# Expert jobs in plain float32 on four column groups, fed by a ring of 112 KB in large pieces

**Profiler page.** The page is one execution under the profiler, slowest core; times in us unless marked ns, Lnnn a source line. Parts: engine busy times, 40 slices in busy tenths (PEclk is TensorE's granted clock), DMA queues, the critical chain, the costliest instruction groups (busy, mean ns, idle before and its releaser), DMA issues.

```text
span 1458.9 us, 19214 instructions
## 1 busy us (share of the span) xinstructions
PE 1442.7 (99%) x6982; PEld 1189.6 (82%) x6982; DVE 1142.1 (78%) x841; ACT 970.2 (66%) x820; POOL 110.0 (8%) x186
## 2 busy tenths in 40 slices
PE   9999999999999999999999999999999999999998
PEld 7857888888998888888888888888888888888886
DVE  5756445545555798989898899989898999888997
ACT  5445444334566677777787787787777778777775
POOL 3002000001000540010010010010001001000001
PEclk9999999999999999999999999999999999999999
DMA  8709555553643599999999999999999999999995
GB/s 263 273 1 331 196 179 173 197 192 115 217 145 116 183 382 384 362 394 383 364 383 394 363 371 397 369 362 399 383 353 388 388 369 376 392 371 364 383 380 189
DMA packets 177458, 445.88 MB, mean 306 GB/s; under 512 B 8770, under 2 KB 19074, under 8 KB 161284
## 3 DMA queue, kind: packets, MB, share of 16 engines
q1 hardware_dynamic: 173440, 431.56, 81.4%
q0 software_dynamic: 3968, 13.69, 2.7%
q10 hardware_dynamic: 4, 0.01, 0.0%
HBM read 437.33 MB, written 7.90 MB: 305 GB/s over the span
## 4 chain that ended last, share of the span: by engine, by line
PE 91%; DVE 3%; ACT 3%; issue 2%; DMA 0%; ACTq 0%; POOL 0%; DVEq 0%
PE psum L485 27%; PE psum L487 27%; PE psum L486 27%; PE psum L608 2%; PE psum L1070 2%; ACT w_hi L1252 2%; DVE w_lo L1670 1%; PE psum L444 1%; PE psum L467 1%; PE psum L797 0%; PE psum L788 0%; PE psum L474 0%; PE psum L721 0%; PE psum L1102 0%; PE psum L855 0%
## 5 line engine op out<-in xcount | busy, mean ns | idle before, releaser
L1670 DVE TENSOR_TENSOR w_lo<-raw,w_hi 128x2048 fp32r<-128x2048 f32 x378 | 861.9, 2292 | 180.2 <-ACT w_hi L1252 179.0
L1252 ACT ACTIVATE w_hi<-raw 128x2048 fp32r<-128x2048 f32 x378 | 724.6, 1919 | 270.4 <-PE psum L487 270.3
L485 PE MATMUL psum<-w_hi,x_hi 128*128 128x512 f32 (+2 forms) x1216 | 476.7, 392 | 2.9 <-DVE w_lo L1670 2.6
L487 PE MATMUL psum<-w_hi,x_lo 128*128 128x512 f32 (+2 forms) x1216 | 470.0, 386 | 0.0
L486 PE MATMUL psum<-w_lo,x_hi 128*128 128x512 f32 (+2 forms) x1216 | 469.3, 386 | 0.0
L485 PEld LDWEIGHTS psum<-w_hi,x_hi 128*128 128x128 f32 x1216 | 228.4, 188 | 50.2 <-DVE w_lo L1670 5.5
L487 PEld LDWEIGHTS psum<-w_hi,x_lo 128*128 128x128 f32 x1216 | 228.3, 188 | 46.1
L486 PEld LDWEIGHTS psum<-w_lo,x_hi 128*128 128x128 f32 x1216 | 228.7, 188 | 43.0
L485 PE MATMUL psum<-w_hi,h_hi 128*128 128x512 f32 x576 | 225.3, 391 | 0.0
L487 PE MATMUL psum<-w_hi,h_lo 128*128 128x512 f32 x576 | 224.2, 389 | 0.0
L486 PE MATMUL psum<-w_lo,h_hi 128*128 128x512 f32 x576 | 224.1, 389 | 0.0
(11 more groups left out here) (276 smaller groups left out, 971.8 us busy)
## 6 DMA issues: line engine op xcount, KB each, us to landing
raw<-in_l_w_gate SPq DMA_DIRECT2D x126, 1024.0 KB, 7.3
raw<-in_l_w_up SPq DMA_DIRECT2D x126, 1024.0 KB, 7.6
raw<-in_l_w_down SPq DMA_DIRECT2D x126, 1024.0 KB, 7.2
raw<-in_l_w_in SPq DMA_DIRECT2D x10, 1024.0 KB, 6.4
raw<-in_l_w_out SPq DMA_DIRECT2D x8, 1024.0 KB, 5.9
raw<-in_l_w_in SPq DMA_DIRECT2D x6, 768.0 KB, 14.2
raw<-in_l_w_mem_kv SPq DMA_DIRECT2D x4, 1024.0 KB, 5.9
ys<-xn SPq DMA_DIRECT2D x4, 512.0 KB, 8.5
```

The lines of the kernel that those rows point to most:

```text
L485: pe.matmul(out, x[0], w[0], start=first, stop=False, skip_group_check=True)
L487: return pe.matmul(out, x[1], w[0], start=False, stop=last, skip_group_check=True)
L1252: act.activation(w_hi[:, m % CUT, :], raw[:, n % RAW, :], ACT.Copy).then_inc(hi_ok, 1)
L1670: dve.tensor_tensor(w_lo[:, m % CUT, :], raw[:, n % RAW, :], w_hi[:, m % CUT, :].bitcast(F32), ALU.subtract).then_inc(lo_ok, 1)
```

**Timings so far.**

| | us |
|---|---|
| median of 3 runs | 1460.51 (1460.16 to 1460.75) |
| span of the profiled execution | 1458.9 |
| PE busy | 1442.7 (99%) |
| DVE busy | 1142.1 (78%) |
| ACT busy | 970.2 (66%) |

**Computes.**

```python
SEQ, D_MODEL, D_FF, N_EXPERTS, TOP_K = 256, 1024, 3584, 8, 2

def swiglu(x, w_gate, w_up, w_down):
    return (jax.nn.silu(x @ w_gate) * (x @ w_up)) @ w_down

def moe_swiglu(x, w_router, w_gate, w_up, w_down):
    ...
    logits = jnp.matmul(xt, w_router, preferred_element_type=jnp.float32)
    top_vals, top_idx = lax.top_k(logits, TOP_K)
    top_w = jax.nn.softmax(top_vals, axis=-1)
    gates = jnp.sum(jax.nn.one_hot(top_idx, N_EXPERTS, dtype=jnp.float32) * top_w[..., None], axis=1)
    out = jnp.zeros((B * S, D), jnp.float32)
    for e in range(N_EXPERTS):
        y = swiglu(xt, w_gate[e], w_up[e], w_down[e]).astype(jnp.float32)
        out = out + gates[:, e:e + 1] * y
```

**Patch.** The high and low parts are gone from the expert jobs: the pieces are multiplied as they land, in plain float32. The rows of a job are at most 96, in three groups (g) of 32. For each, four matmuls have the same 32 rows as stationary operand, write the four column groups of the array (psum partitions 0-31, 32-63, 64-95, 96-127), and each moves a quarter of the piece's columns (384 or 512). The hidden values are multiplied by DVE and turned by one DVE transpose in blocks of 32 x 32. The hidden dimension is taken in two blocks, 1536 and 2048, where it was seven of 512. The weights of a job come in 46 pieces: the gate and up pieces are 128 rows of 1536 or 2048 columns (768 KB and 1 MB), the down pieces 1 MB. They go through a ring of 28672 columns (112 KB in each partition), which lies over the storage of raw, w_hi, w_lo, x_hi and x_lo; a load waits until PE has done with the piece under it, and in the first job until the raw buffer is free or the second mixer's last product is done. The first six jobs are written out one after the other, the rest run in a loop, the last one apart. An expert chosen by more than 96 tokens gets a second job, by more than 192 a third.

```diff
-CAP = P
-MAX_JOBS = NE + NE // 2 - 1
+CAP = 96
+MAX_OVER = 2 * S // (CAP + 1)
+MAX_JOBS = NE + MAX_OVER
 NJ = MAX_JOBS + 1
 SLOTS = 2 * S
...
+G = 32
+NGRP = CAP // G
+QUAD = P // G
+FB_E = (1536, 2048)
+FF_E = (0, 1536)
+RING = 28672
...
+        act_e = memb[:, :, :].rearrange("p t d -> p (t d)")
+        hid_e = work[:, 0:1536]
+        y_low = work[:, 1536:2048]
+        turned_e = [reg_a[:, 0:NGRP * FB_E[0] // QUAD], reg_b[:, 0:NGRP * FB_E[1] // QUAD]]
+        picked = reg_a[:, 1152:1152 + KD * CAP].rearrange("p (k s) -> p k s", k=KD)
...
+            def source(self, e):
+                lo, hi = FF_E[self.blk], FF_E[self.blk] + FB_E[self.blk]
+                if self.kind == "d":
+                    c = FB_E[self.blk] // P
+                    rows_of = t["l1_w_down"][bass.ds(e, 1), lo:hi, :].rearrange("e (p c) n -> p (e c) n", c=c)
+                    return rows_of[:, 2 * self.i:2 * self.i + 2, :]
+                w = t["l1_w_gate" if self.kind == "g" else "l1_w_up"]
+                return w[bass.ds(e, 1), self.i * P:(self.i + 1) * P, lo:hi].rearrange("e p n -> p e n")
+            def dest(self):
+                return self.tile.rearrange("p (c n) -> p c n", c=2 if self.kind == "d" else 1)
...
+        job_pieces = []
+        ring_at = 0
+        for kind, blk in (("g", 0), ("u", 0), ("g", 1), ("u", 1), ("d", 0), ("d", 1)):
+            for i in range(FB_E[blk] // P // 2 if kind == "d" else KD):
+                width = 2 * D if kind == "d" else FB_E[blk]
+                job_pieces.append(Piece(kind, blk, i, ring_at, width))
+                ring_at = (ring_at + width) % RING
+        assert ring_at == 0
+        NJP = len(job_pieces)
+        piece_at = {(x.kind, x.blk, x.i): m for m, x in enumerate(job_pieces)}
+        under = []
+        for m, x in enumerate(job_pieces):
+            older = [n for n in range(m - NJP, m)
+                     if job_pieces[n].at < x.at + x.width and x.at < job_pieces[n].at + job_pieces[n].width]
+            under.append(max(older))
...
+                def expert_cols(kind, blk):
+                    w = FB_E[blk] // QUAD
+                    b0 = 0 if kind == "g" else NGRP
+                    for k in range(KD):
+                        x = landed(kind, blk, k)
+                        for g in range(NGRP):
+                            for c in range(QUAD):
+                                ins = pe.matmul(psum[G * c:G * c + G, b0 + g, 0:w], picked[:, k, G * g:G * g + G],
+                                                x[:, w * c:w * c + w], start=(k == 0), stop=(k == KD - 1),
+                                                skip_group_check=True)
+                        ins.then_inc(eaten, 1)
+                def expert_down(blk):
+                    pe.wait_ge(turned_ok, 2 * j + blk + 1)
+                    h = turned_e[blk].rearrange("p (g c s) -> p g c s", g=NGRP, s=G)
+                    n = FB_E[blk] // P // 2
+                    for i in range(n):
+                        x = landed("d", blk, i).rearrange("p (c n) -> p c n", c=2)
+                        first, final = blk == 0 and i == 0, blk == 1 and i == n - 1
                         for c in range(2):
-                            cc = 2 * half + c
-                            h = [y[:, b % 2, cc * P:(cc + 1) * P] for y in (h_hi, h_lo)]
-                            ins = thrice(bank(hf), h, [y[:, c, hf * 512:(hf + 1) * 512] for y in w],
-                                         b == 0 and cc == 0, b == NB - 1 and cc == CB - 1)
-                        if b == NB - 1 and half == 1:
-                            end(ins, ("y", hf))
-                    if b == NB - 1 and half == 1:
-                        job_free[m] = ("y", 1)
-                    else:
-                        use(ins, m)
+                            for q, (hf, g) in enumerate(((0, 0), (0, 1), (0, 2), (1, 0))):
+                                pe.matmul(psum[G * q:G * q + G, 6, :], h[:, g, 2 * i + c, :],
+                                          x[:, c, hf * 512:(hf + 1) * 512], start=(first and c == 0),
+                                          stop=(final and c == 1), skip_group_check=True)
+                        for q, (g, c) in enumerate(((1, 0), (2, 0), (1, 1), (2, 1))):
+                            ins = pe.matmul(psum[G * q:G * q + G, 7, :], h[:, g, 2 * i + c, :], x[:, c, 512:1024],
+                                            start=first, stop=final, skip_group_check=True)
+                        ins.then_inc(eaten, 1)
...
+                pe.wait_ge(picked_ok, j + 1)
+                expert_cols("g", 0)
+                expert_cols("u", 0)
+                pe.wait_ge(gate_out, 2 * j + 1)
+                expert_cols("g", 1)
+                pe.wait_ge(up_out, 2 * j + 1)
+                expert_cols("u", 1)
+                pe.wait_ge(y_out, j + 1)
+                pe.wait_ge(y_mid, j + 1)
+                expert_down(0)
+                if last:
+                    turn_last()
+                else:
+                    next_rows()
+                expert_down(1)
...
+                def gate(blk):
+                    w = FB_E[blk] // QUAD
+                    act.wait_ge(eaten, NJP * j + piece_at["g", blk, KD - 1] + 1)
+                    if blk == 1:
+                        act.wait_ge(up_out, 2 * j + 1)
+                    act.activation(act_e[:, 0:NGRP * w].rearrange("p (g c) -> p g c", g=NGRP),
+                                   psum[:, 0:NGRP, 0:w], ACT.Silu).then_inc(gate_out, 1)
...
+                    act.activation(pickT, bank(0, 0, 2 * P).rearrange("p (t s) -> p t s", t=NT), ACT.Copy)\
...
+                    others_high(0)
+                    others_high(1)
+                else:
+                    act.activation(picked.rearrange("p (b k) s -> p b k s", b=2),
+                                   psum[:, 0:2, 0:4 * CAP].rearrange("p b (k s) -> p b k s", k=4), ACT.Copy)\
+                        .then_inc(picked_ok, 1)
+                act.wait_ge(table_ok, 1)
+                act.wait_ge(moved, 16 * j + TABLED)
+                act.wait_ge(eaten, NJP * j + NJP)
+                act.activation(y_low[G:2 * G, :], psum[2 * G:3 * G, 7, :], ACT.Copy)
+                act.activation(y_low[2 * G:3 * G, :], psum[3 * G:4 * G, 7, :], ACT.Copy)
+                act.activation(y_sb[0:G, 512:1024], psum[3 * G:4 * G, 6, :], ACT.Copy).then_inc(y_low_ok, 1)
+                act.activation(y_sb[0:CAP, 0:512], psum[0:CAP, 6, :], ACT.Copy,
+                               scale=gate_of[0:CAP, bass.ds(j, 1)]).then_inc(y_out, 1)
...
+                def hidden(blk):
+                    w = FB_E[blk] // QUAD
+                    x = hid_e[:, 0:NGRP * w]
+                    if blk == 1:
+                        dve.wait_ge(turned_ok, 2 * j + 1)
+                    dve.wait_ge(gate_out, 2 * j + blk + 1)
+                    dve.wait_ge(eaten, NJP * j + piece_at["u", blk, KD - 1] + 1)
+                    dve.tensor_tensor(x.rearrange("p (g c r) -> p g c r", g=NGRP, r=G),
+                                      act_e[:, 0:NGRP * w].rearrange("p (g r c) -> p g c r", g=NGRP, r=G),
+                                      psum[:, NGRP:2 * NGRP, 0:w].rearrange("p g (r c) -> p g c r", r=G),
+                                      ALU.mult).then_inc(up_out, 1)
+                    dve.wait_ge(up_out, 2 * j + blk + 1)
+                    dve.transpose(turned_e[blk], x).then_inc(turned_ok, 1)
+                hidden(0)
+                hidden(1)
+                if last:
+                    for tt in range(NT):
+                        others_low(tt)
+                dve.wait_ge(table_ok, 1)
+                dve.wait_ge(y_low_ok, j + 1)
+                for g in (1, 2):
+                    ins = dve.tensor_tensor(y_sb[G * g:G * g + G, 512:1024], psum[G * (g - 1):G * g, 7, :],
+                                            y_low[G * g:G * g + G, :], ALU.add)
+                ins.then_inc(y_mid, 1)
+                dve.wait_ge(y_mid, j + 2)
+                dve.tensor_scalar(y_sb[0:CAP, 512:1024], y_sb[0:CAP, 512:1024], gate_of[0:CAP, bass.ds(j, 1)], None,
...
+            def expert_load(e, x):
+                sp.dma_start(x.dest(), x.source(e)).then_inc(x.landed, 16)
+            mixed_last = bk.full(("mix", 1, 1, 1))
...
+            for m, x in enumerate(job_pieces):
+                if under[m] >= 0:
+                    sp.wait_ge(eaten, under[m] + 1)
+                elif x.at + x.width <= RAW * PW:
+                    sp.wait_ge(*free_after[PRE - RAW + (x.at + x.width - 1) // PW])
                 else:
-                    w = t["l1_w_gate" if kind == "g" else "l1_w_up"]
-                    src = w[bass.ds(e, 1), 4 * half * P:4 * (half + 1) * P, b * FB:(b + 1) * FB]\
-                        .rearrange("e (k p) n -> p (e k) n", p=P)
-                load(m, src)
-            def cut_of(j, m):
-                return lo_ok, NPC * j + (BASE + m - RAW + 1)
-            for m in range(RAW):
```

(124 more changed lines are left out.)

254 lines of the change are left out of this document (75 added, 179 removed).

**Forecast.** The prediction took the DMA to bound the jobs: loads from about 479 us, 866 us for 355 MB at 410 GB/s, to 1345, plus 17 us behind, gave 1362 us (98 less), range 1330 to 1430.

**After the run.** The edit saved 5.0% of the run time.

The changed kernel takes 1387.39 us (1386.04 to 1387.72) where the kernel before took 1460.34 us in the same series: a ratio of 0.9502, 95% interval 0.9488 to 0.9515, 73 us less. It is faster, as forecast, and 25 us slower than the 1362 us forecast.

The account below looks back on a forecast made before the run.

Parts of the forecast that it names:

- what a float32 matmul costs: In the expert jobs, a plain float32 matmul of 512 columns takes 10.47 / 24 = 0.44 us, giving PE 55 us a job.
- TensorE would leave the path: In the expert jobs, PE needs only 55 us a job, so it stops setting the time and the DMA does.
- The DMA's rate: Weight loads of the jobs, now all in 6 or 8 KB runs, move an estimated 410 GB/s; at 378, about 1435 us.
- the limit of 2 KB runs alone: Loads of the kernel before: a full DMA share moved 351 GB/s with 2 KB runs, 372 mixed with a third of 8 KB.
- The forecast pace of the DMA: Loads of one expert job, 44.04 MB at 410 GB/s, take 107 us.
- The end of the loads: Ring opens at about 479 us; the remaining 355 MB at 0.41 take 866 us, so loading ends at 1345 us.
- the end follow the last load by 17 us: After the last piece, merge, norm and store take 17 us, up from about 13, as y halves pass more copies.
- Groups that do not run side by side: Column groups one after the other cost 220 us a job, about 2,270 us in all; strongest slower way, slower overall 0.11.
- A ninth job: An expert with over 96 tokens needs another job, costing 107 us, about 1470 us in all; no chance of its own.
- A lowered clock on a half idle TensorE: In the jobs, a lowered PE clock brings PE only to 110 us, level with the DMA; no chance of its own.

**Why the prediction was right in its direction and 25 us too low.**

**The cause of the gain.** The changed kernel is faster because an expert job keeps TensorE for 109.1 us where it kept it for 119.1 us, and there are eight jobs. TensorE sets the time in both kernels: with half of the weight bytes loaded the kernel before took 1461.61 us for 1461.17, and the changed one 1387.11 for 1387.39. Of the 10.0 us a job, 7.4 are in the products and 2.6 in the turns (transposes) on TensorE, counted in the two traces from the start of each matmul to the start of the next. Before, 504 matmuls of 512 columns, in three fp32r products, took 115.8 us a job, 0.230 each on average (most of them 0.227, as in the timeline at 1443.68, 1443.91, 1444.14), and the turns 3.3 us. After, the products in plain float32 took 108.4 us and the turns, those of the next rows alone, 0.7. Against these 80 us in eight jobs, 4.9 us were lost behind the last job and 1.6 ahead of the first, so 73.4 us remained in the profiled executions.

Both forms come to the same number of column steps here, 504 x 512 = 258048 a job. That is the arithmetic of this case and no law. The kernel before passes every column three times. In the changed one a plain float32 matmul costs four steps a column (512 columns took 0.87 us, four times 0.22), the 96 rows are three groups of 32, and four column groups share the columns: 4 x 3 / 4 = 3. The 7.4 us come from the time of 512 steps, 0.215 us in plain float32 and 0.230 in fp32r; why these differ no run tested. Without the groups, with the 96 rows as one operand and everything else as it is, a job took 144.9 us and the kernel, in one run, 1676.75 us: then the change would have been a loss of 216 us.

The Trainium skill, TensorEngine Tiling (Array Packing), Theoretical Speedup, gives up to 4 times for a dimension of at most 32 and says under Key Properties that tiles can load weights and multiply in parallel; the trace agrees: the kernel with groups issued 4.0 times as many records of its products in the same time as the one without, at the same full clock. The Trainium skill, FP8 and Floating Point Precision, TensorE Precision Notes, states four passes through the array for true float32; here 512 columns took 0.87 us, four times 512 / 2.4 GHz = 0.213 us.

**The step that failed: what a float32 matmul costs.** The prediction took 24 records of plain float32 in 10.47 us as 24 matmuls, 0.44 us each. With 192 matmuls of 384 columns and 360 of 512 on four column groups side by side, it got 55 us a job for TensorE. Such a matmul leaves two records, so there were 12, at 0.87 us, and the same sum gives 110 us. The count was there to be checked: the loop in the code makes 32 of these products and the trace has 64 records. Measured are 109.1 us a job. From that one error came the second, that TensorE would leave the path and the DMA set the pace: TensorE was never idle in the jobs, and with half of the bytes the time stayed.

**The DMA's rate: the number was right, the argument for it was not.** Forecast were 410 GB/s with long runs; the changed kernel moved 410 to 415, but only because TensorE asked for that much. With 21 us of TensorE's work taken out of each job, the kernel took 1367.91 us, TensorE waited for the loads, and the DMA reached 416 to 419 GB/s and 106.9 us a job, which is its limit in this kernel. The prediction called 351 GB/s the limit of 2 KB runs alone and 372 that of the old mix, two thirds of them. They were what the kernel before asked for, since half of the bytes left its time as it was. With the same 2 KB runs in the changed kernel the DMA moved 371 GB/s in a stretch of gate and up pieces alone and 393 in the mix, with TensorE waiting. The prediction took a DMA share of 1.0 as a sign of the limit; the share stood at 1.02 with 379 GB/s, at 1.04 with 397 and at 1.01 with 415. The longer runs were of use all the same: with the short ones the changed kernel took 1412.90 us, 26 us more, as 393 GB/s is less than the 410 to 415 that TensorE asks for. The Trainium skill, DMA: Bandwidth & Descriptors, Where 436 GB/s comes from, puts the ceiling of the ports at 435 GB/s; none of the 40 slices on a page here passed 421.

**Why the error cost only 25 us: luck.** The forecast pace of the DMA was 107 us a job and TensorE's true pace is 109.1; by chance the two limits lie 2.2 us apart, and so the time fell into the range that the prediction gave, with the wrong engine in the lead. The end of the loads was forecast for 1345 us. The last load was issued at 1333.5 us and such loads land 12.4 us later, at 1346. But the prediction let the end follow the last load by 17 us, and at that time TensorE had 23.5 us of work in the ring: the first matmul behind the jobs started at 1369.5. Behind that stood 16.0 us, where the forecast had 17 in all and the kernel before 11.1. So 1346 + 23.5 + 16.0 = 1385.5, the span. The 4.9 us more at the end are in two waits and in the clock:

```profile
1372.85 0.80 PE L1165 MATMUL psum<-h_hi,late 96*128 96x512 f32 x1 [2.17 <-ACT h_hi L1536]
1374.11 0.80 PE L1168 MATMUL psum<-h_lo,late 96*128 96x512 f32 x1 [0.47 <-DVE h_lo L2012]
1374.71 0.63 PE L1165 MATMUL psum<-h_hi,late 96*128 96x512 f32 x1
1375.13 0.63 PE L1168 MATMUL psum<-h_lo,late 96*128 96x512 f32 x1
```

TensorE waits 2.17 us for the copies of y, and behind the waits its matmuls of 512 columns follow every 0.43 us, at a granted clock of 0.50 from 1373 to 1379 us, its level of 1.2 GHz, where those behind the jobs of the kernel before followed every 0.23.

**The step that was not made: the six jobs written out.** The prediction gave this part of the change no price. With the first six jobs put back in the loop the kernel took 1425.74 us, 38 us more, so half of the gain of 73 us hangs on it. At each of the six turns TensorE stood still for 3.7 to 4.4 us without a wait. Behind five of them its granted clock was at 0.50, its level of 1.2 GHz, before it came back, and the products of gate and up took some 75 us instead of 72.4; at the first turn it stopped a second time, for 2.3 us, and the clock stayed at 1.00. A turn cost 6.6 to 7.1 us. The kernel before has the same loop and no such stop; its timeline at the turn shows the last product of one job and the first of the next at the usual distance:

```profile
733.06 0.39 PE L487 MATMUL psum<-w_hi,h_lo 128*128 128x512 f32 x1
733.29 0.39 PE L485 MATMUL psum<-w_hi,x_hi 128*128 128x512 f32 x1
```

So the turn costs something only in the new form of the job. No run isolates the reason, but the traces point at the fetching of instructions. The new job has 552 matmuls in its products, each with two records, where the old one had 504 with one. The DMA queue that carries instructions moved this between 600 and 1300 us, for whichever engine, in the kernel before, in the changed one with its jobs written out, and in the one with the six jobs in the loop (packets, MB, share):

```profile
q8 instruction: 1, 0.02, 0.0%
...
q8 instruction: 57, 0.93, 0.5%
...
q8 instruction: 66, 1.08, 0.6%
```

The old job turned in its loop almost without fetching; the new one is fetched again for every job, in packets of 16 KB. In each of the six stops such a packet starts, 1.1 to 1.8 us after TensorE fell still (at 722.7 us in the stop from 721.4 to 725.3). Written out, the jobs need nearly as many packets and TensorE never stops. That it runs out of instructions only where the program jumps back is an argument that fits these figures; a loop around a job with fewer matmuls would test it. The Trainium skill, Advanced Engine Details and Errata, Control Flow Timing, prices a compare and branch at about 108 ns, 36 times less than the stop, so the branch by itself would not explain it. The Trainium skill, TensorE: Matmul & The Clock Gate, Part 1, says that the throttled state is the default and activity releases it; the trace agrees at five of the six turns, with 0.50 behind the stop and, in the one at 721.4 us, 1.00 again from 732 us on.

**The rivals.** Groups that do not run side by side, at 2,270 us, did not come: they overlap fully. A ninth job did not come either, with eight turns of each block in the trace. A lowered clock on a half idle TensorE, forecast to bring it to 110 us a job, did not come: the granted clock was 1.00 in the jobs. That TensorE took 109.1 us all the same has the other cause, two records for one matmul, which doubles the time as half a clock would.

**What to carry to other kernels.**

Before a duration from a trace prices an operation, divide the records by the calls in the code: one matmul can leave two. A DMA share near 1.0 does not say that the DMA is the limit; compare its rate with what the busy engine asks for, and then take some of that engine's work out, which shows how close behind the second limit stands (here 106.9 behind 109.1 us a job). A loop turn that costs nothing in one form of a loop's body cost 6.6 to 7.1 us in another, made of more instructions: look for a gap without a wait at the turn, and try the jobs written out. Here that was worth 38 us.

**What the runs showed of the hardware.**

- Four plain float32 matmuls on the four column groups take 0.86 us together (24 records of 512 columns, 12 matmuls, every 2.57 us in the down part), as long as one such matmul over the whole array (0.87 us, 24 records in 10.47 us).
- 512 column steps took 0.215 us on average in plain float32 and 0.230 in fp32r, each at a granted clock of 1.00.
- A turn of the loop stopped TensorE for 3.7 to 4.4 us, and its clock was at 0.50 behind five of six stops; the price was 6.6 to 7.1 us a turn. In each stop a packet of 16 KB moved on the queue that carries instructions.
- The DMA moved 416 to 419 GB/s with runs of 6 and 8 KB and 393 GB/s with 2 KB runs for two thirds of the bytes, at a share of 1.01 and 1.03; with 2 KB runs alone it moved 371, at 1.05.
